# Rotary embedding: the swap of halves by SBUF-to-SBUF transfers in place of fp32 matmuls

### What does this kernel compute?

```python
for layer in range(DEPTH):
    h = _rmsnorm(x, norm_g[layer])
    proj = jnp.einsum('bsd,de->bse', h, w_in[layer])
    parts = jnp.split(proj, N_IN_PARTS, axis=-1)
    if layer % 2 == 0:
        qa, ka, va, ga, qb, kb, vb, gb = parts
        oa = _dilated_mixture(_rope(_heads(qa), pos), _rope(_heads(ka), pos), _heads(va))
        ob = _moba(_rope(_heads(qb), pos), _rope(_heads(kb), pos), _heads(vb))
        ...
    else:
        qc, kc, vc, gc, qd, kd, vd, gd = parts
        oc = _diff_attention(_rope(split2(qc), pos), _rope(split2(kc), pos), _heads(vc), ...)
        od = _stick_breaking(_heads(qd), _heads(kd), _heads(vd))
        ...
    x = x + jnp.einsum('bse,ed->bsd', y.astype(x.dtype), w_out[layer])
```

### What does the change do?

Six pairs of tiles (four in the first layer, two in the second) are copied by transfers from proj to a new SBUF buffer, rotated, with the two halves of every head exchanged: four transfers of 32 partitions (128 KB each) for a pair in the first layer, eight of 16 partitions (64 KB each) in the second. GpSimd issues them once the pair has left PSUM. The minus sign moves from the rotation matrix into the sine table. The rotation matmuls, their matrix and the waits on them go; VectorE multiplies the copy by the sine in place. The first two rotary tiles are due one beat earlier than before.

```diff
--- before.py
+++ after.py
@@ -84,7 +84,7 @@
 
 
 CONST_SIZES = [("ident", 128), ("ones", 128), ("eps", 1), ("one", 1), ("halves", 2), ("quarters", 4),
-               ("rot0", 128), ("rot1", 128), ("suffix", 128), ("before01", 128), ("notbefore", 128),
+               ("suffix", 128), ("before01", 128), ("notbefore", 128),
                ("dilated", 512), ("causal", 512), ("cos0", 512), ("sin0", 512), ("cos1", 512), ("sin1", 512),
                ("chunk_tri", 128), ("chunk_all", 128), ("half_a", 128), ("half_b", 128),
                ("gdn_masks", 256), ("tri01", 128)]
@@ -113,17 +113,11 @@
     put("quarters", (p // 32 == np.arange(4)[None, :]).astype(np.float32))
     for n, dim in ((0, 64), (1, 32)):
         half = dim // 2
-        rot = np.zeros((128, 128), np.float32)
-        for i in range(128):
-            if i % dim < half:
-                rot[i + half, i] = -1.0
-            else:
-                rot[i - half, i] = 1.0
-        put(f"rot{n}", rot)
+        sign = np.where(p % dim < half, -1.0, 1.0)
         inv = np.float32(10000.0) ** (-np.arange(half, dtype=np.float32) / np.float32(half))
         ang = np.arange(S, dtype=np.float32)[None, :] * inv.astype(np.float32)[np.arange(128) % half][:, None]
         put(f"cos{n}", np.cos(ang).astype(np.float32))
-        put(f"sin{n}", np.sin(ang).astype(np.float32))
+        put(f"sin{n}", (sign * np.sin(ang)).astype(np.float32))
     put("suffix", (p >= f).astype(np.float32))
     put("before01", (p < f).astype(np.float32))
     put("notbefore", np.where(p < f, 0.0, NEG).astype(np.float32))
@@ -210,7 +204,7 @@
             return sems[name]
 
 
-        IN_LAYER_0 = dict(rope_c_landed=48, rotated=8, rot_read=8, roped=8, qk_hi_ready=8, qk_split=8, sc_done=24,
+        IN_LAYER_0 = dict(rope_c_landed=32, rotated_0=128, rotated_1=128, rot_read=8, roped=8, qk_hi_ready=8, qk_split=8, sc_done=24,
                           sc_read=24, neg_max=4, l_probs=32, normed=8, turned=24, pt_read=24, v_turned=4,
                           v_tok_ready=4, l_o=4, o_read=4, gates=3, y1=4, y1_hi_ready=4, y1_ready=4)
 
@@ -262,7 +256,6 @@
                    for n in range(2)]
         cos_sb = wl.take("cos_sb", [128, S])
         sin_sb = wl.take("sin_sb", [128, S])
-        rotation = wl.take("rotation", [128, 128])
         mask_sb = wl.take("mask_sb", [128, 2, 512])
         attn_c = wl.take("attn_c", [128, 4, 128])
         small = wl.take("small", [128, 320])
@@ -271,12 +264,12 @@
         qk_hi1 = wl.take("qk_hi1", [128, S], F32R)
         xl = Region(X0, H0)
         probs = xl.take("probs", [128, 4, 1280])
+        rotated = nc.alloc_sbuf_tensor_at("rotated", [128, 4, S], F32, offset=X0)
         probs_t_at = xl.at
         probs_t = xl.take("probs_t", [128, 2, 1280])
         qk_hi2 = xl.take("qk_hi2", [128, S], F32R)
         qk_hi3 = nc.alloc_sbuf_tensor_at("qk_hi3", [128, S], F32R, offset=ROOT_AT)
         qk_hi = (qk_hi0, qk_hi1, qk_hi2, qk_hi3)
-        rot_sin = squares
         sp_split = nc.alloc_sbuf_tensor_at("sp_split", [128, 2, 1280], F32R, offset=probs_t_at)
         sums_r = nc.alloc_sbuf_tensor_at("sums_r", [128, 2, 128], F32R, offset=SQUARES_AT + 4 * S)
         x_res = nc.alloc_sbuf_tensor_at("x_res", [128, KT, S], F32, offset=H0 + 4 * KT * S)
@@ -384,7 +377,8 @@
         Z_BANKS = ((4, 5), (4, 5), (6, 4))
 
 
-        ROPE_AT = (34, 36, 38, 40, 82, 84, 86, 88)
+        ROPE_AT = (33, 35, 38, 40, 82, 84, 86, 88)
+        ROPE_HALF = (32, 16)
         V_AT = ((52, 99), (52, 100))
         PAIR_AT = ((46, 61, 93, 108), (46, 55, 64, 73))
         STICK_AT = (84, 103)
@@ -534,18 +528,37 @@
                         pool.wait_ge(sq_used, n)
                         nc.gpsimd.tensor_tensor(root[:, cols], root[:, cols], squares[:, t % 2, cols], ALU.add).then_inc(sq_used, 1)
 
+            def swap_halves(l, pair):
+
+                half = ROPE_HALF[l]
+                t = ROPED[l][2 * pair]
+                pool.wait_ge(bank_free, G_L[l] + (1, 2, 4, 5)[pair] + 2)
+                for r in range(0, P128, half):
+                    r2 = r + half if r % (2 * half) == 0 else r - half
+                    pool.dma_start(rotated[r:r + half, 2 * (pair % 2):2 * (pair % 2) + 2, :],
+                                   proj[r2:r2 + half, t:t + 2, PAD:PAD + S]).then_inc(sem(f"rotated_{pair % 2}"), 16)
+
             add_squares(0, range(16))
             for l in range(2):
                 if l == 1:
                     pool.wait_ge(sem("roped"), 8)
-                for dst, name, n in ((rotation[:, :], f"rot{l}", 128), (cos_sb[:, :], f"cos{l}", 512), (sin_sb[:, :], f"sin{l}", 512)):
+                for dst, name, n in ((cos_sb[:, :], f"cos{l}", 512), (sin_sb[:, :], f"sin{l}", 512)):
                     pool.dma_start(dst, consts[:, CONST[name]:CONST[name] + n]).then_inc(sem("rope_c_landed"), 16)
-                if l == 0:
+                if l == 1:
+                    pool.wait_ge(sem("x_spilled"), 64)
+                    swap_halves(l, 0)
+                    swap_halves(l, 1)
+                else:
+                    swap_halves(l, 0)
                     for dst, name, n in ((mask_sb[:, 0, :], "dilated", 512), (mask_sb[:, 1, :], "causal", 512),
                                          (attn_c[:, 0, :], "chunk_all", 128), (attn_c[:, 1, :], "suffix", 128),
                                          (attn_c[:, 2, :], "before01", 128), (attn_c[:, 3, :], "notbefore", 128)):
                         pool.dma_start(dst, consts[:, CONST[name]:CONST[name] + n]).then_inc(sem("attn_c_landed"), 16)
                     pool.dma_start(lam_sb, lam_rows.partition_broadcast(128)).then_inc(sem("attn_c_landed"), 16)
+                    swap_halves(l, 1)
+                    pool.wait_ge(sem("turned"), 6)
+                    swap_halves(l, 2)
+                    swap_halves(l, 3)
                 for k in range(4):
                     add_squares(l + 1, range(4 * k, 4 * k + 4))
                     if l == 0:
@@ -649,20 +662,6 @@
                     if between is not None and between[0] == k:
                         sum_squares(between[1])
 
-            def rope(l, beat):
-                for n, t in enumerate(ROPED[l]):
-                    yield from beat.until(ROPE_AT[n])
-                    if n == 0:
-                        pe.wait_ge(*since("rope_c_landed", l, 16 * 3))
-                        pe.wait_ge(bank_free, G_L[l] + 2 + 2)
-                    if n == 4:
-                        pe.wait_ge(bank_free, G_L[l] + 5 + 2)
-                        pe.wait_ge(*since("sc_read", l, 12))
-                    if n >= 2:
-                        pe.wait_ge(*since("rot_read", l, n - 1))
-                    pe.matmul(ps[:, 4 + n % 2, :], rotation[:, :], proj[:, t, PAD:PAD + S], start=True,
-                              stop=True).then_inc(sem("rotated"), 1)
-
             def turn_values(l, br, beat):
 
                 for part in range(2):
@@ -692,8 +691,6 @@
                     yield from beat.until(PAIR_AT[l][n] + 2 * st)
                     if st == 0:
                         pe.wait_ge(*since("qk_split", l, 8 if l == 0 and n >= 2 else 4))
-                        if l == 0 or n == 0:
-                            pe.wait_ge(*since("rot_read", l, 8 if n >= 2 else 4))
                     if 6 * n + 2 * st >= 1:
                         pe.wait_ge(*since("sc_read", l, 6 * n + 2 * st))
                     for i, at in blocks:
@@ -853,10 +850,10 @@
             for l in range(2):
                 beat = Beats()
                 if l == 0:
-                    beat.along(rope(l, beat), turn_values(l, 0, beat), turn_values(l, 1, beat),
+                    beat.along(turn_values(l, 0, beat), turn_values(l, 1, beat),
                                *(scores(l, n, beat) for n in range(4)), *(pair_values(n, beat) for n in range(4)))
                 else:
-                    beat.along(rope(l, beat), turn_values(l, 0, beat), norm_sums(0, beat), norm_sums(1, beat),
+                    beat.along(turn_values(l, 0, beat), norm_sums(0, beat), norm_sums(1, beat),
                                *(scores(l, n, beat) for n in range(4)), *(diff_values(n, beat) for n in range(4)),
                                turn_values(l, 1, beat), stick(0, beat), stick(1, beat))
                 for s in range(U_IN):
@@ -2012,15 +2009,14 @@
                 for n, t in enumerate(ROPED[l]):
                     tile = proj[:, t, PAD:PAD + S]
                     yield from beat.until(ROPE_AT[n] + 1)
-                    if n % 4 == 0:
-                        dve.wait_ge(bank_free, G_L[l] + (5 if n else 2) + 2)
-                        dve.wait_ge(*since("rope_c_landed", l, 16 * 3))
-                    dve.wait_ge(*since("rotated", l, n + 1))
-                    V.tensor_tensor(rot_sin[:, n % 2, :], ps[:, 4 + n % 2, :], sin_sb[:, :], ALU.mult)\
-                     .then_inc(sem("rot_read"), 1)
+                    if n == 0:
```

(6 more changed lines are left out.)

### What does the profiler show before the change?

The page is one execution under the profiler, slowest core; times in us unless marked ns, Lnnn a source line. Parts: engine busy times, 40 slices in busy tenths (PEclk is TensorE's granted clock), DMA queues, the critical chain, the costliest instruction groups (busy, mean ns, idle before and its releaser), DMA issues.

```text
span 2805.1 us, 34010 instructions
## 1 busy us (share of the span) xinstructions
PE 2759.4 (98%) x14052; PEld 2257.4 (80%) x14052; DVE 1493.9 (53%) x1791; ACT 828.8 (30%) x872; POOL 180.8 (6%) x167
## 2 busy tenths in 40 slices
PE   7999999999999999999999999999999999999997
PEld 6777777887888788788788888888888888888886
DVE  5556567763545554523855453544445454545458
ACT  4336255633412332322422221212212121212212
POOL 4002000340000000011100000000000000000004
PEclk9999999999999999999999999999999999999999
DMA  5125311452222221232322222222222322222242
GB/s 198 70 76 195 114 61 61 151 184 90 97 90 90 75 76 47 84 127 106 121 104 96 99 91 105 91 105 91 94 102 90 106 90 103 92 93 103 91 165 76
DMA packets 44400, 287.60 MB, mean 103 GB/s; under 512 B 5152, under 2 KB 9376, under 8 KB 10448
## 3 DMA queue, kind: packets, MB, share of 16 engines
q1 hardware_dynamic: 39616, 260.06, 25.9%
q0 software_dynamic: 4336, 24.84, 2.3%
q10 hardware_dynamic: 288, 0.43, 0.0%
HBM read 268.54 MB, written 16.78 MB: 102 GB/s over the span
## 4 chain that ended last, share of the span: by engine, by line
PE 94%; DVE 4%; ACT 1%; issue 0%; DMA 0%; DVEq 0%; SPq 0%; ACTq 0%
PE ps L1337 10%; PE ps L1339 10%; PE ps L1338 10%; PE ps L642 10%; PE ps L644 10%; PE ps L643 9%; PE ps L1355 5%; PE ps L1354 5%; PE ps L1353 5%; PE ps L1233 1%; PE ps L1232 1%; PE ps L1234 1%; PE ps L824 1%; PE ps L823 1%; PE ps L822 1%; PE ps L962 1%
## 5 line engine op out<-in xcount | busy, mean ns | idle before, releaser
L1407 ACT ACTIVATE w_hi<-raw 128x2048 fp32r<-128x2048 f32 x227 | 434.5, 1914 | 1169.6 <-PE ps L1339 475.4
L1983 DVE TENSOR_TENSOR w_lo<-raw,w_hi 128x2048 fp32r<-128x2048 f32 x228 | 528.2, 2317 | 472.1 <-ACT w_hi L1407 462.3
L642 PE MATMUL ps<-h_hi,w_hi 128*128 128x512 f32 x1216 | 494.4, 407 | 15.7 <-DVE h_lo L1988 15.7
L1337 PE MATMUL ps<-h_hi,w_hi 128*128 128x512 f32 x1280 | 498.5, 389 | 3.2 <-issue 2.3
L1339 PE MATMUL ps<-h_hi,w_lo 128*128 128x512 f32 x1280 | 498.0, 389 | 0.0
L1338 PE MATMUL ps<-h_lo,w_hi 128*128 128x512 f32 x1280 | 498.0, 389 | 0.0
L644 PE MATMUL ps<-h_hi,w_lo 128*128 128x512 f32 x1216 | 475.6, 391 | 0.0
L643 PE MATMUL ps<-h_lo,w_hi 128*128 128x512 f32 x1216 | 475.4, 391 | 0.0
L642 PEld LDWEIGHTS ps<-h_hi,w_hi 128*128 128x128 f32 x1216 | 229.0, 188 | 74.5 <-issue 27.7
L1337 PEld LDWEIGHTS ps<-h_hi,w_hi 128*128 128x128 f32 x1280 | 240.3, 188 | 55.0 <-issue 4.0
L1339 PEld LDWEIGHTS ps<-h_hi,w_lo 128*128 128x128 f32 x1280 | 240.3, 188 | 50.0
(11 more groups left out here) (444 smaller groups left out, 3000.6 us busy)
## 6 DMA issues: line engine op xcount, KB each, us to landing
raw<-weights SPq DMA_DIRECT2D x232, 1024.0 KB, 4.8
x_spill<-X POOLq DMA_DIRECT2D x8, 1024.0 KB, 7.1
X<-x_in SPq DMA_DIRECT2D x4, 1024.0 KB, 11.1
x_res<-x_in SPq DMA_DIRECT2D x4, 1024.0 KB, 7.7
x<-X POOLq DMA_DIRECT2D x4, 1024.0 KB, 4.7
x_res<-x SPq DMA_DIRECT2D x4, 1024.0 KB, 7.9
X<-x_spill POOLq DMA_DIRECT2D x4, 1024.0 KB, 9.3
x_back<-x_spill POOLq DMA_DIRECT2D x4, 1024.0 KB, 8.9
```

The source lines that it names most:

```text
L642: pe.matmul(o, w_hi[:, s % 2, w], h_hi[:, t, :], start=(t == 0), stop=False)
L1337: pe.matmul(o, w_hi[:, s % 2, w], h_hi[:, t, :], start=(t == 0), stop=False)
L1407: A(w_hi[:, slot, :], raw[:, slot, :], ACT.Copy).then_inc(w_hi_ready, 1)
L1983: V.tensor_tensor(w_lo[:, slot, :], raw[:, slot, :], w_hi[:, slot, :].bitcast(F32), ALU.subtract).then_inc(w_ready, 1)
```

### How fast was the old version?

| what | value |
|---|---|
| measured time, median of 3 | 2806.55 us |
| profiled execution, its own time | 2806.98 us |
| its span | 2805.1 us |
| mean granted TensorE clock | 0.998 |
| TensorE busy, whole span | 2759.4 us (98%) |
| VectorE busy, whole span | 1493.9 us (53%) |
| TensorE busy from 60 to 160 us | 100.00 us |
| TensorE busy from 270 to 330 us | 60.00 us |
| rotation matmuls (L663) | 12, as 24 records of 590 ns, from 67.1 to 339.7 us |
| VectorE idle, waiting for them | 15.1 us in 12 waits |
| DMA, mean rate over the span | 103 GB/s |
| issue of a constant's transfer by GpSimd (L542) | 0.54 us each |

### What was predicted before the run?

The prediction took TensorE to bound the kernel (94% of the chain of waits), so twelve rotations of 0.86 us come off the end: 2806.6 - 10.3 = 2796.3 us, range 2793.5 to 2800.5, with nothing added for transfers.

### Did it help?

Change in run time: -0.4%.

| | before | after |
|---|---|---|
| measured time, median | 2806.33 us (6 runs, 2805.36 to 2806.92) | 2794.66 us (6 runs, 2794.18 to 2797.22) |
| ratio of after to before | | 0.996, 95% interval 0.9949 to 0.9971 |
| span of the profiled execution | 2805.1 us | 2792.4 us |
| matmul records in the trace (two for each rotation matmul) | 14052 | 14028 |
| TensorE busy, whole span | 2759.4 us | 2747.1 us |

A forecast was written before the change was run, and what follows sets the result against it.

The forecast's parts named there:

- TensorE's share, 10.3 us: On TensorE's stream: each rotation matmul costs 0.86 us by distance between starts; twelve tiles (eight first layer, four second) save 10.3 us.
- VectorE's 15.1 us of waits for the rotations in the kernel before: On VectorE: the forecast kept its three operations per tile and put no saving from it in the sum.
- The transfers cost nothing: On GpSimd's queue and DMA engines: 32 added transfers cost time only if VectorE waits and low parts come late; none summed.
- The time at which the second pair is needed, 73.7 us: First layer, third tile's product with the sine: from 75.45 to about 73.7 us without three rotations (2.6 us), held by its beat.
- The time at which its copy is there, 73.3 us: Second pair: out of PSUM at 64.5, four issues of about 0.55 us and a 6.6 us landing end at 73.3, just in time.
- The scores begin ten beats, about 14 us, after the first rotation: Second pair: its scores begin only ten beats, about 14 us, after the first rotation, giving room for a late copy.
- A few microseconds late would mostly hide: Second pair, the tightest: a copy a few microseconds late would still mostly hide before the scores; other pairs have more room.
- the way to a slower end: Slow transfers between partitions stall TensorE about 3 us at each of six pairs, 18 us, for 2814 us; chance of slower 0.05.

### Why was the prediction right, and the steps that were off?

**The cause.** The kernel is 11.7 us faster because twelve fp32 matmuls are gone from TensorE's stream, which was full where they stood (100.00 us busy between 60 and 160 us). Matching the other matmuls of both traces one by one, the twelve places give 10.9 us. With twelve unread fp32 matmuls put back and everything else as changed, the kernel took 2806.7 us, where the kernel before takes 2806.6: the whole gain is lost again.

**TensorE's share, 10.3 us, from the distance between starts rather than from the records.** Right in kind and 5% small. The prediction took 0.86 us for a rotation, and the traces give 0.907. It had measured only until the second matmul behind the rotation. In the kernel before, the next eight still start 0.2315 us apart on average instead of 0.2267, which adds 0.04. With four unread matmuls in a row one costs 0.87 us. The Trainium skill, "FP8 and Floating Point Precision", section TensorE Precision Notes, counts four passes through the array for true fp32. The Trainium skill, "TensorE: Matmul & The Clock Gate", section Back-to-back issue gap, gives an isolated matmul at the full clock its columns divided by 2.4 GHz and 2.5 ns more. By these an estimate for 512 columns is 4 x 215.8 ns = 0.86 us, and the traces agree with 0.87 us in a row and 0.91 alone. For matmuls of 512 columns in a stream the same section of the Trainium skill states about 131 ns each; here those of fp32r start 227 ns apart, and the measurement decides.

**VectorE's 15.1 us of waits for the rotations in the kernel before, which the sum left out.** Right. With the matmuls put back VectorE was as free of those waits as in the changed kernel, and the time was that of the kernel before.

**The transfers cost nothing.** Right: without them the kernel took 2794.9 us, with them 2794.7 and 2795.4 us in two sets of runs. VectorE waited for them 1.8 us in all, and TensorE never did. One place where transfers can cost was not in the prediction: GpSimd's closing DRAIN, which lasts 4.9 us in the kernel before and 7.4 us with the 32 transfers. In the changed kernel it ends just 0.2 us behind the last store's landing, so it is still hidden but for less than 0.1 us: from VectorE's last operation to the end of the kernel it is 3.48 us, and 3.43 in the kernel before.

**The time at which the second pair is needed, 73.7 us.** Wrong, without effect. The prediction held that the third tile's beat (a step of six matmuls) keeps VectorE until then. Its own terms, 75.45 us less three rotations of 0.86, give 72.9. And a beat is only a place in an engine's program. Once no matmul's result was awaited, VectorE ran ahead and stood at the third tile at 70.67 us, where it waited 0.31 us for the copy.

**The time at which its copy is there, 73.3 us.** Also off: it was there at 71.0. Of the 2.3 us between, about 1.0 is the start of the queue's four issues, at 63.50 instead of 64.5, since all of this profile began earlier (by 1.34 us at 60 us); some 0.5 is one issue counted twice, as the time to landing runs from the start of an issue; and 0.8 is the landing itself, 5.8 us for this pair's last transfer where 6.6 (a mask from memory) had been taken. What counts for the sum is the room behind the copy: this pair's last low part ended at 77.0 us, and the scores began at 82.2, so 5.2 us were to spare.

**The scores begin ten beats, about 14 us, after the first rotation.** Misread, without effect: it was twelve beats. In the kernel before the first rotation began at 67.14 us and the scores 20.0 us later:

```profile
87.17 0.50 PE L703 MATMUL ps<-qk_hi,qk_hi 64*128 64x512 f32 x2
```

**A few microseconds late would mostly hide, and the way to a slower end.** The first is borne out, the second in kind, at one pair of tiles of the six that it named. With the transfers cut into pieces of 8 partitions the copy came 9.4 us later (8.8 with the start allowed for); 5.2 us of that were hidden, and TensorE stood still for 3.5 us. That was not the end of the bill: the clock then ran at half, 1.2 GHz, until 91.7 us, 5.2 us behind the stall, and the place cost 6.0 us. The prediction had priced such a stall at its own length. The finer pieces cost another 3.2 us at the very end, where GpSimd's closing DRAIN took 10.6 us. That kernel took 2806.3 us, all of the gain lost, and about 9.2 us of it is traced to the transfers.

**What is left over.** The medians of all runs, 2806.5 us before (50 runs) and 2794.8 us after (11 runs), are 11.7 us apart, the means 11.3 us: 0.4 to 0.8 us more than the twelve matmuls. The start moves by more than that. Eight profiles of six kernels had the full clock between 18.7 and 21.8 us, and until then matmuls start 0.43 us apart; two profiles of the same kernel before had it at 21.8 and 20.3 us. The Trainium skill, "TensorE: Matmul & The Clock Gate", section What you observe, lets the transition vary from run to run by 0.5 us either way; the traces agree that it varies, but by 3 us here. Yet with 12 and with 48 matmuls put back the medians exceeded the matmuls' own time by about 1 us both times. In the profile with 48, 1.6 us of slow clock near 1411 us more than account for that; in the one with 12 it is 0.9 us in small steps between 345 and 2790 us, against 0.5 in the kernel before. Whether the fp32 matmuls have a part in these steps, or the runs with few samples fell so, stays open.

### What carries over to other kernels?

Where TensorE's stream is full, price a matmul by how far it pushes its neighbours apart, over ten or so of them, and let nothing else into the sum: here 0.9 us for a plain fp32 one of 128x128 by 128x512, against 0.23 us for one of fp32r. A permutation of partitions can go to the DMA engines when the copy is wanted some microseconds after its source is ready, in few large pieces: every piece is about 0.53 us of the issuing queue, whatever shares that queue waits behind it, and GpSimd's closing DRAIN grows with their number. In 96 pieces in place of 32 it ended the kernel 3.2 us later. Measure the room from the last dependent operation to the matmul that reads it, and price a stall beyond it above its length, for the clock can fall behind it.

### What did the runs show of the hardware?

- A stall of TensorE of 3.5 us came with 6.8 us at half clock, 5.2 of them behind it, and cost 6.0 us in all. A wait of 2.3 us that is in every kernel here, at 1369 us in the changed kernel, came with 3.4 us at half clock in two profiles of eight (from 1375.2 us with the fine transfers and from 1411.3 us with 48 matmuls more) and with none in the others; it then cost 1.5 and 1.6 us.
- Issuing a transfer of 8 partitions (2 rows of 2 KB each) held GpSimd as long as one of 16 or 32: 0.557 us against 0.530 us in the median, and the landings were alike too, 2.8 us in the median. The count of transfers set the time, not their size.
- GpSimd's closing DRAIN went with the number of transfers that GpSimd had issued: 4.8 us after 48, 4.9 after 50, 7.4 after 80 (four profiles) and 10.6 after 144.
- Two profiles of one unaltered program differed by 1.3 us in span (2805.1 and 2803.8 us), 0.66 us of it before 22 us.
